# Loading a layer's six A weight units as three pairs, the third pair requested ahead of the last squares

## The edit

For the second layer `a_begin` makes three units of two `win` blocks each, a block in each half of a slot, where it made six units that used half a slot each. `half` tells the projections which half to read. `ask` puts one more weight request into the plan, behind the output projections of the last token group and ahead of its squares. The first layer's units stay as they were.

```diff
+    def ask(self, n):
+        if self.order is None:
+            return
+        for _ in range(n):
+            self.put(Weight(self.asked, *self.order[self.asked]))
+            self.asked += 1
...
     def a_begin(self, l):
-        return [(c, self.unit("win", l * 30 + c, 1024, c > 0)) for c in range(6)]
+        if l == 0:
+            return [(c, self.unit("win", c, 1024, c > 0), 0) for c in range(6)]
+        us = [self.unit("win2", l * 30 + c, 2048, c > 0) for c in range(0, 6, 2)]
+        return [(c, us[c // 2], c % 2) for c in range(6)]
...
-    def out_norms(self, us, l, sub, J, nk, which, nl, after_group=None):
+    def out_norms(self, us, l, sub, J, nk, which, nl, after_group=None, ahead=0):
...
             if after_group is not None:
                 after_group(g)
+            if g == NG - 1:
+                self.ask(ahead)
             prev = self.squares(which, nl, g)
...
-                    left.append(self.out_norms(us, 0, "d", J, nj, "m", 1, lambda g: self.put(StoreX(g))))
+                    left.append(self.out_norms(us, 0, "d", J, nj, "m", 1, lambda g: self.put(StoreX(g)), 1))
...
-                wv = unit_k(it.u, 1024, 8)
+                wv = unit_k(it.u, 1024, 8, it.half * 1024)
...
-                e.dma_start(out=WS[:, it.u % NS, 0:it.n], in_=dram[it.src][it.idx], max_dma_last_dim=4096).then_inc(
-                    *s_unit[it.u % NS].up(("unit", it.u)))
+                if it.src == "win2":
+                    i = e.dma_start(out=WS[:, it.u % NS, :].rearrange("p (a n) -> p a n", a=2),
+                                    in_=win_d[it.idx:it.idx + 2].rearrange("a p n -> p a n"), max_dma_last_dim=4096)
+                else:
+                    i = e.dma_start(out=WS[:, it.u % NS, 0:it.n], in_=dram[it.src][it.idx], max_dma_last_dim=4096)
+                i.then_inc(*s_unit[it.u % NS].up(("unit", it.u)))
```

More of the change, by code:

```diff
@@ L44 @@
 Scale = namedtuple("Scale", "nn which l g c on tn last")
-ProjF = namedtuple("ProjF", "key u g h bank bn")
-ProjV = namedtuple("ProjV", "key u g q bank bn")
+ProjF = namedtuple("ProjF", "key u half g h bank bn")
+ProjV = namedtuple("ProjV", "key u half g q bank bn")
 Keep = namedtuple("Keep", "key l stage s p i g bank bn")
@@ L156, in a_begin @@
     def a_begin(self, l):
-        return [(c, self.unit("win", l * 30 + c, 1024, c > 0)) for c in range(6)]
+        if l == 0:
+            return [(c, self.unit("win", c, 1024, c > 0), 0) for c in range(6)]
+        us = [self.unit("win2", l * 30 + c, 2048, c > 0) for c in range(0, 6, 2)]
+        return [(c, us[c // 2], c % 2) for c in range(6)]
     def a_group(self, l, pro, g, at=None, then=None):
-        for c, u in pro:
+        for c, u, half in pro:
             b = 4 + self.turn("db", 4)
@@ L164, in a_group @@
             for h in range(4):
-                self.put(ProjF(key, u, g, h, b, bn) if c < 5 else ProjV(key, u, g, h, b, bn))
+                self.put(ProjF(key, u, half, g, h, b, bn) if c < 5 else ProjV(key, u, half, g, h, b, bn))
             self.put(Keep(key, l, "A", 0, 0, c, g, b, bn))
@@ L189, in pair_proj @@
                 for h in range(4):
-                    self.put(ProjF(key, u, g, h, b, bn) if i < 2 else ProjV(key, u, g, h, b, bn))
+                    self.put(ProjF(key, u, 0, g, h, b, bn) if i < 2 else ProjV(key, u, 0, g, h, b, bn))
                     if h < 3:
```

## The program it belongs to

```python
def reference(x, c, ...):
    for l in range(DEPTH):                      # DEPTH = 2
        ...
        h = modulate(rms_norm(x, norm_mix_g[l]), sh_m, sc_m)
        x = x + g_m[:, None, :] * hybrid_mixer(h, w_in[l], ...)   # A, B and C attention, merged
        h = modulate(rms_norm(x, norm_ffn_g[l]), sh_f, sc_f)
        x = x + g_f[:, None, :] * swiglu(h, w_ffn_in[l], w_ffn_out[l])
    return rms_norm(x, final_norm_g)

def hybrid_mixer(h, w_in, ...):
    proj = jnp.einsum('bsd,de->bse', h, w_in)   # the first 768 columns are A's q, k and v
    ...
```

## Baseline

| | |
|---|---|
| median of 3 runs | 2633.5 us (2631.29 to 2636.08) |
| profiled execution | 2631.45 us, span of its slowest core 2629.6 us |
| spans of the eight cores | 2621.8 to 2629.6 us |
| TensorE matmul busy | 2479.1 us (94%) |
| VectorE, ScalarE, GpSimd busy | 39%, 35%, 11% |
| chain that ended last | PE 87%, DVE 4%, issue 3%, DMA 3%, ACT 2% |
| TensorE idle before, for `win` loads | 14.5 us in 4 waits, longest 8.2 us |

### One profiled run, no edit

The page is one execution under the profiler, slowest core; times in us unless marked ns, Lnnn a source line. Parts: engine busy times, 40 slices in busy tenths (PEclk is TensorE's granted clock), DMA queues, the critical chain, the costliest instruction groups (busy, mean ns, idle before and its releaser), DMA issues.

```text
span 2629.6 us, 46679 instructions; the slowest of 8 cores (2621.8 to 2629.6 us)
## 1 busy us (share of the span) xinstructions
PE 2479.1 (94%) x17944; PEld 1302.7 (50%) x17944; DVE 1035.1 (39%) x1815; ACT 910.6 (35%) x1198; POOL 297.8 (11%) x356
## 2 busy tenths in 40 slices
PE   3889999999999999999988899998999999999998
PEld 1456567654444444444434566676444444444443
DVE  1554433424445323232265443333444462322316
ACT  2446665442224310101143566645222252011012
POOL 3402010000002110000130100100000120000002
PEclk9999999999999999999999999999999999999999
DMA  9304322203224542433431111121122332222213
GB/s 212 55 16 73 63 36 52 42 13 46 40 42 121 81 81 44 69 65 65 89 113 30 17 18 19 30 58 25 28 45 37 75 103 41 41 38 36 46 26 129
DMA packets 66534, 148.35 MB, mean 56 GB/s; under 512 B 6592, under 2 KB 19456, under 8 KB 64272
## 3 DMA queue, kind: packets, MB, share of 16 engines
q0 software_dynamic: 55712, 99.76, 24.0%
q1 hardware_dynamic: 10608, 45.61, 5.0%
HBM read 228.12 MB, written 16.97 MB: 93 GB/s over the span
## 4 chain that ended last, share of the span: by engine, by line
PE 87%; DVE 4%; issue 3%; DMA 3%; ACT 2%; POOL 0%; DVEq 0%; ACTq 0%; POOLq 0%
PE ps L674 74%; PE ps L673 13%; DVE sb_OTM L1072 2%; DMA sb_WS<-win 1%; ACT sb_PT L916 1%; DMA sb_WS<-wada 1%; DVE sb_RCP L1066 1%; DVE sb_W L1009 0%; DVE sb_XT L974 0%; DVE sb_TMPF L983 0%; DVE sb_W L1007 0%; ACT sb_HT L894 0%; DVE sb_XT L1110 0%; DMA sb_WS<-wfi 0%; DVE sb_RCP L1062 0%
## 5 line engine op out<-in xcount | busy, mean ns | idle before, releaser
L674 PE MATMUL ps<-sb_HT,sb_WS 128*128 128x512 bf16 (+1 forms) x5760 | 1324.3, 382 | 24.8 <-DMA sb_WS<-win 10.3
L674 PEld LDWEIGHTS ps<-sb_HT,sb_WS 128*128 128x128 bf16 (+1 forms) x5760 | 554.2, 98 | 682.2 <-issue 54.3
L916 ACT ACTIVATE sb_PT<-ps 128x1024 bf16<-128x1024 f32 x454 | 459.6, 1024 | 381.8 <-PE ps L673 376.5
L674 PE MATMUL ps<-sb_W,sb_WS 128*128 128x512 bf16 x1920 | 418.0, 379 | 0.6 <-DVE sb_W L1117 0.6
L941 ACT ACTIVATE sb_TMPF<-ps 128x512 f32<-128x512 f32 x176 | 104.7, 597 | 696.0 <-PE ps L674 696.0
L1117 DVE TENSOR_TENSOR sb_W<-ps,sb_TMPF 128x512 bf16<-128x512 f32 x176 | 121.4, 691 | 484.5 <-PE ps L674 472.0
L674 PEld LDWEIGHTS ps<-sb_W,sb_WS 128*128 128x128 bf16 x1920 | 187.5, 98 | 226.7 <-issue 1.6
L673 PE MATMUL ps<-sb_W 128*128 128x512 bf16 (+3 forms) x1212 | 295.6, 334 | 0.0
L673 PE MATMUL ps<-sb_W,sb_PT 128*128 128x65 bf16 x3792 | 207.5, 193 | 69.9 <-DVE sb_OTM L1072 34.9
L673 PEld LDWEIGHTS ps<-sb_W,sb_PT 128*128 128x128 bf16 x3792 | 173.3, 97 | 174.8 <-issue 121.3
L1110 DVE SCALAR_TENSOR_TENSOR sb_XT<-ps,sb_modT,sb_XT 128x512 f32<-128x512 f32 x256 | 186.4, 748 | 154.1 <-PE ps L674 153.5
(11 more groups left out here) (76 smaller groups left out, 1304.9 us busy)
## 6 DMA issues: line engine op xcount, KB each, us to landing
sb_WS<-wada POOLq DMA_DIRECT2D x48, 512.0 KB, 8.7
sb_WS<-wfi POOLq DMA_DIRECT2D x44, 512.0 KB, 5.3
sb_WS<-wmg POOLq DMA_DIRECT2D x48, 384.0 KB, 4.9
sb_XT<-x SPq DMA_DIRECT2D x8, 2048.0 KB, 17.6
sb_WS<-win POOLq DMA_DIRECT2D x60, 256.0 KB, 4.6
sb_WS<-wfo POOLq DMA_DIRECT2D x24, 512.0 KB, 5.3
xs<-sb_XT SPq DMA_DIRECT2D x4, 2048.0 KB, 6.3
sb_XT<-xs SPq DMA_DIRECT2D x4, 2048.0 KB, 17.2
```

Of the source, the lines that this page charges most:

```text
L674: return e.matmul(o, lhsT=l_, rhs=r_, start=st, stop=sp)
L916: i = e.activation(out=PTF[:, pp * 1024:(pp + 1) * 1024], in_=PSA[:, base * GS:(base + 2) * GS], func=AF.Exp)
```

## On the chip

New time over old: 0.9955, so close to no change.

The changed kernel takes 2621.06 us (median of 5 runs); its ratio to the kernel before is 0.9955, 95% interval 0.9938 to 0.9973. On the 2633.5 us of before that is 11.9 us less, between 7.1 and 16.3. Some executions of both kernels ran with one die at a lower granted clock and are left out of the ratio.

What follows compares the result with a forecast made beforehand. The prediction took the layer boundary to be bound by TensorE except for one wait. 8.18 us of wait plus 1.3 us of slow start gave 9.5 us: 2633.5 - 9.5 = 2624.0 us, range 2620 to 2630.

Steps and rivals of the forecast that it cites:

- Behind the stretch nothing is given back: After the layer boundary: nothing there has been waiting for weights, so the gain was expected to reach the end.
- The wait goes whole and no new one comes: Token group 0 of second-layer A: TensorE's 8.18 us wait vanishes; third load has some 18 us until unit 4.
- the 8 to 12 us that I had estimated: Landing time of the third 512 KB load behind group 2's store; 5.3 us as a rule.
- The slow side: Third load holds GpSimd or lands 12 us late or more; TensorE waits at unit 4; about 2637 us; slower: 0.04.
- The sum, 9.5 us: Gain at the layer boundary: 8.18 us of wait plus 1.3 us of slow start behind it.
- the slow start behind the wait: 24 A matmuls after the wait took 6.74 us against 5.43 us at the earlier rate: 1.3 us more.
- the store beside them: Last 2 MB store of x, issued just before the late requests for four A units; no size given.

## Review

### Why the prediction was right

**The cause.** The gain is one wait of TensorE at the layer boundary, with the slow matmuls behind it. Before, the loads of A's units 2 to 5 were requested behind the last group's squares, 3.2 us after TensorE had begun token group 0 and beside a 2 MB store, and TensorE waited 8.66 us for them (mean of the cores). After the change no core waits, and from the start of group 0 to that of group 1 it takes 13.31 us where it took 24.30. These 10.99 us agree with the time: a ratio of 0.9955 (0.9938 to 0.9973) is 11.9 us (7.1 to 16.3), and the mean span of the eight cores is 2616.3 us over the changed kernel's 5 executions that count and 2627.9 us over 18 of the kernel before, run with the experiments: 11.6 us apart. The two profiled executions alone are 8.3 us apart in that mean, because token group 0 starts 2.4 us later in the one after (at 1347.5 us in the mean, before at 1345.1); within the one execution before, its start varies from 1341.2 to 1349.7 us between the cores. Behind the stretch nothing is given back, as the prediction had it: from the start of group 1 to the end the cores take 1256.3 us before and 1256.7 after (means).

**The wait goes whole and no new one comes: right.** The third load was asked for about 17 us before its first unit was due and landed in 10.5 us on the slowest core (8.5 to 10.5 over all cores), inside the 8 to 12 us that I had estimated for a load behind a store, with nearly 7 us to spare. The estimate was given without its working; the row that bears on it is the third unit's load before the change, 1361.51 - 1352.93 = 8.6 us beside a store.

**The slow side, a third load that holds GpSimd or lands late: did not happen.** Its price, about 2637 us, had no working either. The request of the third load cost GpSimd 0.76 us and kept no square waiting. Even with four single requests ahead of the squares, the last of them waiting for the last output projection, the sum of squares found its squares done 5 us before, and the kernel ran at 0.9955 as well.

**The sum, 9.5 us: too small by some 1.5 us.** The time of 2621.06 us lies in the range of 2620 to 2630, near its lower end. The term that I mis-sized most is the slow start behind the wait. I took 1.3 us from the slowest core; over eight cores it is 2.33 us (10.99 less 8.66), and that core had the least of it: the 24 matmuls took 6.74 us there and up to 8.18 elsewhere. The wait adds the rest: 8.18 us there, 8.66 in the mean. On the slowest core the granted clock is 0.50 in the first 2.7 us behind the wait and 1.00 from 1364.4 us on, so TensorE is at 1.2 GHz and then again at 2.4. The weight loads of these first matmuls start 0.43 us apart, (1364.03 - 1361.89) / 5; before the wait the matmuls start 0.216 us apart, (3.62 - 0.38) / 15 with 0.38 us as the length of one. The section "Wait — 56ns, not 53.3ns?" of the Trainium skill's "TensorE: Matmul & The Clock Gate" has 426.7 and 215.7 ns for 512 columns at the two levels; the trace agrees.

**Which part of the change did it.** The prediction gave the gain to both parts. With the pairs kept and the third request put back behind the squares, the ratio was 0.9994 (0.9984 to 1.0004): TensorE waited 7.23 us at unit 4 in place of 8.66 at unit 2. With single units and all four requests put ahead of the squares it was 0.9955 (0.9942 to 0.9967), the whole gain. So it is the place of the requests in GpSimd's queue. Pairing lets one early request do what four did in that run; with fewer than four early single requests nothing was tried.

**Why the late loads took so long.** I had the store beside them in the account but gave it no share. With only that store held back, the four loads landed in 4.8 to 6.8 us (medians of the cores) in place of 9.4 to 11.6, and the stretch fell from 24.30 to 19.46 us, ratio 0.9982 (0.9972 to 0.9992). So, with the requests late, 4.8 of the 11.0 us go with the store and 6.2 stay; with the requests early all 11.0 go although the store stays where it was. So the store makes a late request dearer. The section "SWDGE vs HWDGE vs iDMA" of the Trainium skill's "DMA: Bandwidth & Descriptors" says that loads issued by GpSimd and stores issued by SyncE use the same engines, which take turns between their queues; that the loads get faster when the store moves away agrees with it.

### What to carry to other kernels

Where an engine both issues loads and computes, look at what stands in front of a load in its queue: a request that could go out as soon as its slot is read may be standing behind arithmetic that waits for something later. Move the request to the slot's release, and check that the work that it now precedes has slack. Size such a gain on all cores, and count the slow matmuls behind a wait as well as the wait.

### What was not expected of the hardware

- What TensorE loses in slow matmuls hardly followed the length of the wait. By the stretch less its 13.31 us without a wait and less the wait itself, the means of the cores are 2.33 us behind 8.66, 2.33 us behind 7.23 and 2.07 us behind 4.08. From core to core it varies more: in the kernel before from 1.55 us (core 5, wait 8.18) to 3.00 us (core 3, wait 8.01).
- A 512 KB load asked for 1 to 2 us after a 2 MB store landed in 9.8 to 12.1 us with the pairs alone (the last group's store) and in 8.5 to 10.5 us in the changed kernel (the store of the group before); the page of the kernel before has 5.3 us as the median for such loads.
